# Gate stage of a PEER layer: two of four weighted one-hot rows on GpSimd, none on ScalarE

## Chip, cores and metric

The kernel runs on one core of a Trainium2 chip. The metric is the device time of one execution in microseconds (us). Engines are named as in the profile: PE is TensorE (matmuls; PEld are its weight loads), DVE is VectorE, ACT is ScalarE, POOL is GpSimd, SP is SyncE, which here only starts DMAs. All numbers are float32.

## What is computed

The reference is one inference step of a two-layer trunk. Each layer mixes tokens (pooling, dilated attention, RWKV-7) and then applies PEER, a mixture of 128 x 128 single-neuron experts. There are T = 576 tokens of width 1024. The part that matters here is the end of PEER's routing:

```
    s_top, j = lax.top_k(cand, PEER_TOPK)
    eidx = jnp.take_along_axis(cidx, j, axis=-1)
    gate = jax.nn.softmax(s_top, axis=-1)
...
        h = jax.nn.gelu(jnp.einsum('td,thkd->thk', xs, u[es], ...), approximate=False)
        return jnp.einsum('thk,thkd->td', gs * h, v[es].astype(jnp.float32)).astype(x.dtype)
```

Every token picks 8 heads x 16 = 128 experts, each with a gate. An expert's number is i1 * 128 + i2. The kernel does not gather experts: it builds a dense matrix of gates (for each token, 128 x 128, mostly zero) and multiplies all experts densely in the stage that follows.

## The kernel before

The program is a chain of stages; within a stage the five engines run their own instruction lists and meet at semaphores. Each of the two layers runs `norm_transpose`, `project`, `rotate`, the two attentions, `rwkv`, `mix_out`, then `norm_transpose`, `route`, `gates` and `experts`. The change is in `gates` (from L1984), which runs twice, from about 887 us and from about 3501 us of the span.

`route` leaves three tiles with the 128 picks of a token along the partitions and tokens along the columns: `i1T`, `i2T` (the two halves of an expert's number) and `gT` (the gates). For one token the gate matrix is a product of two one-hot matrices: a2[pick, j] = (j == i2) and a1[pick, i] = gate * (i == i1), contracted over the picks on TensorE into PSUM.

The 576 tokens are 9 units (`NU`) of 64 tokens (`UNIT`); a unit is 16 batches (`NB`) of 4 tokens (`TB`). Tiles `g_a1` and `g_a2` (both shown as `g_a` in the profile) have four slots, one batch each; the PSUM tile `g_ps` has four banks, one batch each. Per batch:

- VectorE waits for a free slot (`slots_free`), makes all four a2 rows in one TENSOR_TENSOR (L2023, 128x512) and a1 rows 1, 2 and 3 with one TENSOR_SCALAR each (L2028, 128x128: compare `iota` with `i1T`, multiply by `gT`, both scalars being one value per partition). Then it counts up `hot`. After batch 9 of each unit it also makes the low part of an expert tile (L2017, 128x2048).
- ScalarE makes a1 row 0 in two steps: |iota - i1| (L2090) and relu(g - g * that) (L2096), then counts up `act_hot`. It does this for batch b + 1 just before it waits for the matmuls of batch b (`made`) and moves their bank to `g_stage` (L2125). After batch 3 it also does a GELU (L2104) and the rounding of an expert tile (L2109), after batch 11 another GELU.
- TensorE waits for `hot`, `act_hot` and a free bank (`banks_free`), does the four matmuls of the batch (L2064; eight records), and from unit 1 on six matmuls of the "early" expert product (L228 to L230, `early`), then waits for its own `made` and frees the slot.
- SyncE stores a finished unit to `gate_matrix` (L2159), loads the next expert tile (L2146) and stores the early products (L2150).
- GpSimd has nothing to do in this stage.

Behind the last unit follow 96 early matmuls, and the stage ends when the last store has landed. `experts` begins then.

Of the kernel before, what the change touches and what calls it, by code (L numbers as in the profile page):

```python
# [29 lines left out]
F32 = mybir.dt.float32  # L30
# [3 lines left out]
ALU = mybir.AluOpType  # L34
# [3 lines left out]
P = 128  # L38
# [55 lines left out]
def sbuf(nc, name, shape, dt):  # L94
    return nc.sbuf_tensor(f"{name}_{next(_serial)}", shape, dt)
# [1888 lines left out]
def gates(nc, m, i1T, i2T, gT):  # L1984
# [2 lines left out]


    TB, BUFS = 4, 2
    ACT_TB = 1  # L1990
    NB = UNIT // TB
    assert EARLY_GATES == NU

# [4 lines left out]
    with ExitStack() as ctx:  # L1998
        a1 = ctx.enter_context(sbuf(nc, "g_a1", [P, 4, TB, P], F32))
        a2 = ctx.enter_context(sbuf(nc, "g_a2", [P, 4, TB, P], F32))  # L2000
        dist = ctx.enter_context(sbuf(nc, "g_dist", [P, 2, P], F32))
        ngT = ctx.enter_context(sbuf(nc, "g_minus", [P, TPAD], F32))
        gst = ctx.enter_context(sbuf(nc, "g_stage", [P, BUFS, NKEY, UNIT], F32))
        hst = ctx.enter_context(sbuf(nc, "g_h", [P, 2, EG, T], F32))
        ps = ctx.enter_context(psum(nc, "g_ps", [P, 4, TB, P], F32))
        hp = ctx.enter_context(psum(nc, "g_hp", [P, EG, 2, 512], F32))
        names = ["hot", "act_hot", "act_step", "slots_free", "made", "banks_free", "moved", "unit_free0", "unit_free1",
                 "u_in", "uh", "ul", "h_made", "gelud", "h_stored0", "h_stored1"]
        with stage(nc, *names) as (block, s):
            unit_free = (s.unit_free0, s.unit_free1)  # L2010
# [2 lines left out]
            @block.vector  # L2013
            def _(dve):
                def low(f, j):
                    dve.wait_ge(s.uh, f + 1)
                    nc.vector.tensor_tensor(m.u_lo[j][:], m.u_raw0[:], m.u_hi[j][:].bitcast(F32),  # L2017
                                            ALU.subtract).then_inc(s.ul, 1)

                def unit(w, j):  # L2020
                    for b in range(NB):
                        dve.wait_ge(s.slots_free, w * NB + (b + 1))
                        nc.vector.tensor_tensor(a2[:, b % 4], m.iota[:].unsqueeze(1).to_broadcast([P, TB, P]),  # L2023
                                                i2T[:, bass.ds(w * UNIT + b * TB, TB)].unsqueeze(2)
                                                .to_broadcast([P, TB, P]), ALU.is_equal)
                        for n in range(ACT_TB, TB):
                            t = bass.ds(w * UNIT + (b * TB + n), 1)
                            ins = nc.vector.tensor_scalar(a1[:, b % 4, n, :], m.iota[:], i1T[:, t], gT[:, t],  # L2028
                                                          ALU.is_equal, ALU.mult)
                        ins.then_inc(s.hot, 1)  # L2030
                        if b == 9:
                            low(w, j)

                unit(0, buf(0))
                with dve.Fori(0, (NU - 1) // 2) as i:
                    unit(i * 2 + 1, buf(1))
                    unit(i * 2 + 2, buf(0))
                low(NU, buf(NU))

            @block.tensor  # L2040
            def _(pe):
                def early(f, j, b):

                    e, half = b // 8, (b // 4) % 2
                    t = slice(half * HALF, (half + 1) * HALF)
                    c = slice(e * P, (e + 1) * P)
                    if b == 0:
                        pe.wait_ge(s.ul, f + 1)
                    if b % 8 == 0:
                        pe.wait_ge(s.gelud, f * EG + (e + 1))  # L2050
                    for k in range(2 * (b % 4), 2 * (b % 4) + 2):
                        ins = three_passes(nc, hp[:, e, half, 0:HALF], m.u_hi[j][:, k, c], m.u_lo[j][:, k, c],
                                           m.x_hi[:, k, t], m.x_lo[:, k, t], k == 0, k == KD - 1)
                    if b % 8 == 7:
                        ins.then_inc(s.h_made, 1)

                def unit(w, f=None, j=0):
                    for b in range(NB):
                        q = b % 4
                        pe.wait_ge(s.hot, w * NB + (b + 1))  # L2060
                        pe.wait_ge(s.act_hot, w * NB + (b + 1))
                        pe.wait_ge(s.banks_free, w * NB + (b + 1))
                        for n in range(TB):
                            ins = nc.tensor.matmul(ps[:, q, n, :], a2[:, q, n, :], a1[:, q, n, :],  # L2064
                                                   start=True, stop=True)
                        ins.then_inc(s.made, 1)

                        if f is not None:
                            early(f, j, b)
                        pe.wait_ge(s.made, w * NB + (b + 1))  # L2070
                        pe.sem_inc(s.slots_free, 1)  # L2071

                pe.sem_inc(s.slots_free, 4)
                pe.sem_inc(s.gelud, EG)
                unit(0)
                with pe.Fori(0, (NU - 1) // 2) as i:
                    for j in range(2):
                        unit(i * 2 + (j + 1), i * 2 + j, buf(j))
                for b in range(NB):
                    early(NU - 1, buf(NU - 1), b)  # L2080

            @block.scalar
            def _(act):
                def hot(batch, slot):

                    act.wait_ge(s.slots_free, batch + 1)
                    if batch:
                        act.wait_ge(s.act_hot, batch)
                    for j in range(ACT_TB):
                        nc.scalar.activation(dist[:, j, :], m.iota[:], ACT.Abs,  # L2090
                                             bias=i1T[:, batch * TB + j:batch * TB + j + 1], scale=-1.0
                                             ).then_inc(s.act_step, 1)
                    for j in range(ACT_TB):
                        t = slice(batch * TB + j, batch * TB + j + 1)
                        act.wait_ge(s.act_step, batch * ACT_TB + (j + 2))
                        ins = nc.scalar.activation(a1[:, slot, j, :], dist[:, j, :], ACT.Relu, bias=gT[:, t],  # L2096
                                                   scale=ngT[:, t])
                    ins.then_inc(s.act_hot, 1)

                def gelu(f, e):  # L2100
                    act.wait_ge(s.h_made, f * EG + e + 1)
                    if f >= 2:
                        act.wait_ge(h_stored[f % 2], 16 * (f // 2))
                    nc.scalar.activation(hst[:, f % 2, e, :].rearrange("p (a t) -> p a t", a=2),  # L2104
                                         hp[:, e, :, 0:HALF], ACT.Gelu).then_inc(s.gelud, 1)

                def high(f):
                    act.wait_ge(s.u_in, 16 * (f + 1))
                    nc.scalar.activation(m.u_hi[buf(f)][:], m.u_raw0[:], ACT.Copy).then_inc(s.uh, 1)  # L2109

                act.sem_inc(s.banks_free, 4)
                for k in range(BUFS):
                    act.sem_inc(unit_free[k], 16)
                nc.scalar.activation(ngT[:], gT[:], ACT.Copy, scale=-1.0).then_inc(s.act_step, 1)
                act.wait_ge(s.act_step, 1)
                hot(0, 0)
                for w in range(NU):
                    k = w % BUFS
                    act.wait_ge(unit_free[k], 16 * (w // BUFS) + 16)
                    for b in range(NB):  # L2120
                        batch = w * NB + b
                        if batch + 1 < NU * NB:
                            hot(batch + 1, (b + 1) % 4)
                        act.wait_ge(s.made, batch + 1)
                        nc.scalar.activation(gst[:, k, :, b * TB:(b + 1) * TB],  # L2125
                                             ps[:, b % 4].rearrange("p t i -> p i t"), ACT.Copy
                                             ).then_inc(s.banks_free, 1)
                        if b == 3:
                            if w >= 2:
                                gelu(w - 2, 1)  # L2130
                            high(w)
                        if b == 11 and w >= 1:
                            gelu(w - 1, 0)
                    act.wait_ge(s.banks_free, (w + 1) * NB + 4)
                    act.sem_inc(s.moved, 1)
                gelu(NU - 2, 1)
                high(NU)
                gelu(NU - 1, 0)
                gelu(NU - 1, 1)

            @block.sync
            def _(sp):
# [580 lines left out]
```

## Time and profile before

| | |
|---|---|
| median of three runs | 5258.46 us (5258.14 to 5266.38) |
| span of the profiled execution, first to last instruction | 5254.7 us |
| busy: TensorE, VectorE, ScalarE, GpSimd | 4763.7, 3114.3, 1674.3, 359.2 us |
| the gate stage, both layers | about 2 x 275 us |

The span is that of one profiled execution; the page gives no other time for it, and the runs read 3.8 us more than the span. Busy time is an average over stages with different limits, so the share of an engine over the whole span tells little of the gate stage. The rows of that stage are in a section of their own below. A wait for several semaphores is put down to the one that came last by the profile, which can name the wrong engine.

### The profile page before, as it was taken

What the parts mean: (1) busy time and instruction counts of PE and PEld (TensorE: products, weight loads), DVE (VectorE), ACT (ScalarE), POOL (GpSimd) and SP (SyncE); (2) the same over time, 40 slices, a digit from 0 to 9 for tenths busy, and PEclk for the clock granted to TensorE, in tenths of its full rate; (3) what the DMA queues carried; (4) which work ended last, traced back from release to release, by engine and by line L of the source; (5) the groups of instructions that cost most, each with busy time, mean ns of one, the idle gap of its engine ahead of it and who ended that gap; (6) DMA issues with size and microseconds to landing.
All of it is one profiled execution on the core that took longest, in us unless ns stands there. A gap on an engine that the chain in (4) does not pass through costs nothing. (4 is left out here: it accounts for less than half of the span.)

```text
span 5254.7 us, 99504 instructions
## 1 busy us (share of the span) xinstructions
PE 4763.7 (91%) x39436; PEld 4576.9 (87%) x39436; DVE 3114.3 (59%) x6332; ACT 1674.3 (32%) x2572; POOL 359.2 (7%) x196
## 2 busy tenths in 40 slices
PE   7777796999999999999887768969999999999998
PEld 7656695989999999999885557959899999999998
DVE  3555488865555555547735554888655555555577
ACT  2332223863222222222123322238622222222222
POOL 0200153000000000000002001530000000000000
PEclk9978898999999999999988788989999999999999
DMA  2330121674333333325323311216733333333353
GB/s 94 106 154 9 75 96 39 206 212 163 117 117 117 117 125 130 120 106 181 127 79 125 123 41 47 92 64 193 224 138 117 126 130 119 117 117 117 112 193 122
DMA packets 390914, 631.78 MB, mean 120 GB/s; under 512 B 29208, under 2 KB 327728, under 8 KB 348848
## 3 DMA queue, kind: packets, MB, share of 16 engines
q1 hardware_dynamic: 388688, 620.75, 33.5%
q10 hardware_dynamic: 2016, 8.26, 0.4%
q8 instruction: 128, 2.10, 0.2%
q14 instruction: 82, 0.67, 0.0%
HBM read 526.53 MB, written 152.36 MB: 129 GB/s over the span
## 5 line engine op out<-in xcount | busy, mean ns | idle before, releaser
L228 PE MATMUL ex_op<-ex_ah,ex_vl 128*128 128x288 f32 x3584 | 1062.6, 296 | 7.6 <-DVE ex_acc L2364 6.4
L230 PE MATMUL ex_op<-ex_ah,ex_vh 128*128 128x288 f32 x3584 | 1058.2, 295 | 0.0
L229 PE MATMUL ex_op<-ex_al,ex_vh 128*128 128x288 f32 x3584 | 1057.2, 295 | 0.0
L2364 DVE TENSOR_TENSOR ex_acc<-ex_acc,ex_op 128x576 f32<-128x576 f32 x896 | 673.0, 754 | 547.5 <-PE ex_op L230 540.5
L228 PE MATMUL ex_hp<-x_hi,ex_ul 128*128 128x288 f32 x3072 | 906.8, 295 | 17.2 <-PEq L122 17.2
L230 PE MATMUL ex_hp<-x_hi,ex_uh 128*128 128x288 f32 x3072 | 907.3, 295 | 0.0
L229 PE MATMUL ex_hp<-x_lo,ex_uh 128*128 128x288 f32 x3072 | 906.5, 295 | 0.0
L228 PEld LDWEIGHTS ex_op<-ex_ah,ex_vl 128*128 128x128 f32 x3584 | 673.4, 188 | 15.1 <-DVE ex_acc L2364 15.1
L230 PEld LDWEIGHTS ex_op<-ex_ah,ex_vh 128*128 128x128 f32 x3584 | 673.5, 188 | 0.0
L229 PEld LDWEIGHTS ex_op<-ex_al,ex_vh 128*128 128x128 f32 x3584 | 673.2, 188 | 0.0
L2313 ACT ACTIVATE ex_vh<-ex_v 128x2048 fp32r<-128x2048 f32 x128 | 245.6, 1919 | 1139.7 <-PE ex_op L230 859.9
L228 PEld LDWEIGHTS ex_hp<-x_hi,ex_ul 128*128 128x128 f32 x3072 | 578.3, 188 | 17.8 <-issue 17.6
L229 PEld LDWEIGHTS ex_hp<-x_lo,ex_uh 128*128 128x128 f32 x3072 | 578.2, 188 | 0.0
L230 PEld LDWEIGHTS ex_hp<-x_hi,ex_uh 128*128 128x128 f32 x3072 | 578.2, 188 | 0.0
L2367 DVE TENSOR_TENSOR ex_a<-ex_a,ex_g 128x576 f32<-128x576 f32 x192 | 145.7, 759 | 633.9 <-ACT ex_a L2327 633.4
L2327 ACT ACTIVATE ex_a<-ex_hp 128x576 f32<-128x576 f32 x192 | 125.0, 651 | 798.9 <-PE ex_hp L230 798.9
L2064 PE MATMUL g_ps<-g_a,g_a 128*128 128x128 f32 x2304 | 320.2, 284 | 46.8 <-DVE g_a L2028 25.7
L2064 PEld LDWEIGHTS g_ps<-g_a,g_a 128*128 128x128 f32 x2304 | 295.2, 198 | 58.4 <-DVE g_a L2028 44.4
L2356 DVE TENSOR_TENSOR ex_vl<-ex_v,ex_vh 128x2048 fp32r<-128x2048 f32 x128 | 292.5, 2285 | 0.0
L2023 DVE TENSOR_TENSOR g_a<-iota,i2T 128x512 f32<-128x512 f32 x288 | 198.5, 689 | 81.0 <-PEq L2071 67.3
L2028 DVE TENSOR_SCALAR g_a<-iota,i1T,gT 128x128 f32<-128x128 f32 x864 | 246.2, 342 | 0.0
L2351 DVE TENSOR_TENSOR ex_ul<-ex_u,ex_uh 128x2048 fp32r<-128x2048 f32 x94 | 214.8, 2285 | 17.9 <-ACT ex_uh L2307 17.9
(418 smaller groups left out, 8787.3 us busy)
## 6 DMA issues: line engine op xcount, KB each, us to landing
ex_u<-in_peer_uT SPq DMA_DIRECT2D x128, 1024.0 KB, 7.6
ex_v<-in_peer_v SPq DMA_DIRECT2D x128, 1024.0 KB, 6.8
gate_matrix<-g_stage SPq DMA_DIRECT2D x18, 4096.0 KB, 15.9
ex_g<-gate_matrix SPq DMA_DIRECT2D x128, 576.0 KB, 5.0
dec_k<-in_cache_kT SPq DMA_DIRECT2D x16, 1536.0 KB, 10.8
dec_v<-in_cache_v SPq DMA_DIRECT2D x16, 1536.0 KB, 8.0
out_s_k<-in_cache_k_kept SPq DMA_DIRECT2D x128, 190.5 KB, 6.2
out_s_v<-in_cache_v_kept SPq DMA_DIRECT2D x128, 190.5 KB, 6.3
```

The source lines that it names most:

```text
L228: nc.tensor.matmul(out, w_lo, x_hi, start=first, stop=False)
L229: nc.tensor.matmul(out, w_hi, x_lo, start=False, stop=False)
L230: return nc.tensor.matmul(out, w_hi, x_hi, start=False, stop=last)
L2023: nc.vector.tensor_tensor(a2[:, b % 4], m.iota[:].unsqueeze(1).to_broadcast([P, TB, P]), i2T[:, bass.ds(w * UNIT + b * TB, TB)].unsqueeze( ...
L2028: ins = nc.vector.tensor_scalar(a1[:, b % 4, n, :], m.iota[:], i1T[:, t], gT[:, t], ALU.is_equal, ALU.mult)
L2064: ins = nc.tensor.matmul(ps[:, q, n, :], a2[:, q, n, :], a1[:, q, n, :], start=True, stop=True)
L2313: nc.scalar.activation(v_hi[:, j], v_raw[:, j], ACT.Copy).then_inc(s.vh, 1)
L2327: nc.scalar.activation(a_raw[:, e, :].rearrange("p (a t) -> p a t", a=2), hp[:, e, :, 0:HALF], ACT.Gelu).then_inc(s.gelud, 1)
L2351: nc.vector.tensor_tensor(u_lo[j][:], u_raw[j][:], u_hi[j][:].bitcast(F32), ALU.subtract).then_inc(s.ul, 1)
L2356: nc.vector.tensor_tensor(v_lo[:, j], v_raw[:, j], v_hi[:, j].bitcast(F32), ALU.subtract).then_inc(s.vl, 1)
L2364: nc.vector.tensor_tensor(a, a, o[:, :, 0:HALF], ALU.add).then_inc(s.added, 1)
L2367: nc.vector.tensor_tensor(a_raw[:, e, :].rearrange("p (u t) -> p u t", u=NU), h.rearrange("p (u t) -> p u t", u=NU), gb[:, j, :, e, :], AL ...
```

## The change

GpSimd, idle in this stage, makes a1 rows 0 and 1 of every batch; VectorE makes rows 2 and 3 in place of 1 to 3; ScalarE makes none. GpSimd's semaphore `pool_hot` takes the place of `act_hot` in TensorE's wait. GpSimd runs over all 144 batches and waits only for a free slot. ScalarE's helper `hot`, its tiles `dist` and `ngT` and the instruction that fills `ngT` are gone. The instruction on GpSimd is the same as VectorE's.

```diff
-    ACT_TB = 1
+    POOL_TB = 2
...
-                        for n in range(ACT_TB, TB):
+                        for n in range(POOL_TB, TB):
                             t = bass.ds(w * UNIT + (b * TB + n), 1)
                             ins = nc.vector.tensor_scalar(a1[:, b % 4, n, :], m.iota[:], i1T[:, t], gT[:, t],
                                                           ALU.is_equal, ALU.mult)
...
-                        pe.wait_ge(s.act_hot, w * NB + (b + 1))
+                        pe.wait_ge(s.pool_hot, w * NB + (b + 1))
...
-                        if batch + 1 < NU * NB:
-                            hot(batch + 1, (b + 1) % 4)
                         act.wait_ge(s.made, batch + 1)
...
+            @block.gpsimd
+            def _(pool):
+                for batch in range(NU * NB):
+                    pool.wait_ge(s.slots_free, batch + 1)
+                    for n in range(POOL_TB):
+                        t = slice(batch * TB + n, batch * TB + n + 1)
+                        ins = nc.gpsimd.tensor_scalar(a1[:, batch % 4, n, :], m.iota[:], i1T[:, t], gT[:, t],
+                                                      ALU.is_equal, ALU.mult)
+                    ins.then_inc(s.pool_hot, 1)
```

The order of instructions on ScalarE at the start of the stage, before (`g_a_387` is a1, `g_stage` the unit's result in SBUF):

```order
L2114 ACTIVATE g_minus<-gT 128x640
L2090 ACTIVATE g_dist<-iota,i1T 128x128
L2096 ACTIVATE g_a_387<-g_dist,gT,g_minus 128x128
L2090 ACTIVATE g_dist<-iota,i1T 128x128
L2096 ACTIVATE g_a_387<-g_dist,gT,g_minus 128x128
L2125 ACTIVATE g_stage<-g_ps 128x128x4
```

and now (`ex_uh` is the rounded expert tile, `g_h` takes the GELU):

```order
L2102 ACTIVATE g_stage<-g_ps 128x128x4 x4
L2091 ACTIVATE ex_uh<-ex_u 128x2048
L2102 ACTIVATE g_stage<-g_ps 128x128x4 x16
L2091 ACTIVATE ex_uh<-ex_u 128x2048
L2102 ACTIVATE g_stage<-g_ps 128x128x4 x8
```

The two instructions per batch that stood between the evictions are gone. The order on GpSimd from the end of `route` on, now; before, the two branches stood next to each other with nothing of this stage between:

```order
L1919 TENSOR_TENSOR rt_picked<-rt_picked 128x2x320
L120 UNCONDITIONAL_BRANCH
L2118 UNCONDITIONAL_BRANCH
L2124 ISA
L2124 TENSOR_SCALAR g_a_387<-iota,i1T,gT 128x128 x288
L120 UNCONDITIONAL_BRANCH
```

GpSimd has 288 new instructions per layer.

## Rows read from the trace of the kernel before

**Rows 1.** The page: busy time, share of the span and instructions of each engine.

```profile
PE 4763.7 (91%) x39436; PEld 4576.9 (87%) x39436; DVE 3114.3 (59%) x6332; ACT 1674.3 (32%) x2572; POOL 359.2 (7%) x196
```

**Rows 2.** Stretches of the gate stage: length, PE, PEld, DVE, ACT, POOL busy, PEclk, DMA share, GB/s.

```profile
887.00:920.00 33.00, 24.40 (x129) 21.26 (x130) 29.29 (x78) 25.50 (x52) 0.00 (x0) 0.74 0.18 64
920.00:1146.00 226.00, 214.00 (x1755) 211.56 (x1755) 195.13 (x508) 195.30 (x401) 0.00 (x0) 1.00 0.70 204
```

**Rows 3.** Timeline of TensorE: start us, us, engine, line, what, xcount [idle before <-releaser].

```profile
919.84 1.13 PE L2064 MATMUL g_ps<-g_a,g_a 128*128 128x128 f32 x8 [0.52 <-DVE g_a L2028]
...
954.32 1.05 PE L2064 MATMUL g_ps<-g_a,g_a 128*128 128x128 f32 x8
...
956.00 1.05 PE L2064 MATMUL g_ps<-g_a,g_a 128*128 128x128 f32 x8
...
959.26 1.13 PE L2064 MATMUL g_ps<-g_a,g_a 128*128 128x128 f32 x8 [1.41 <-DVE g_a L2028]
...
1148.86 1.05 PE L2064 MATMUL g_ps<-g_a,g_a 128*128 128x128 f32 x8
```

**Rows 4.** Timeline of ScalarE, around the stall that ends at 959.26.

```profile
955.41 0.60 ACT L2125 ACTIVATE g_stage<-g_ps 128x512 f32<-128x512 f32 x1 [0.27 <-PE g_ps L2064]
955.90 0.64 ACT L2104 ACTIVATE g_h<-g_hp 128x576 f32<-128x576 f32 x1
956.43 1.92 ACT L2109 ACTIVATE ex_uh<-ex_u 128x2048 fp32r<-128x2048 f32 x1
958.24 0.40 ACT L2090 ACTIVATE g_dist<-iota,i1T 128x128 f32<-128x128 f32 x1
958.67 0.49 ACT L2096 ACTIVATE g_a<-g_dist,gT,g_minus 128x128 f32<-128x128 f32 x1
```

**Rows 5.** Timeline of VectorE in the same unit.

```profile
939.80 0.68 DVE L2023 TENSOR_TENSOR g_a<-iota,i2T 128x512 f32<-128x512 f32 x1
940.41 0.85 DVE L2028 TENSOR_SCALAR g_a<-iota,i1T,gT 128x128 f32<-128x128 f32 x3
941.18 0.68 DVE L2023 TENSOR_TENSOR g_a<-iota,i2T 128x512 f32<-128x512 f32 x1
...
957.91 0.85 DVE L2028 TENSOR_SCALAR g_a<-iota,i1T,gT 128x128 f32<-128x128 f32 x3
```

**Rows 6.** Timeline of VectorE in two stages where GpSimd also works.

```profile
238.28 1.22 DVE L619 TENSOR_TENSOR att_s<-att_s,att_stat 128x1024 f32<-128x1024 f32 x1
...
243.73 3.66 DVE L619 TENSOR_TENSOR att_s<-att_s,att_stat 128x1024 f32<-128x1024 f32 x1
...
654.06 0.24 DVE L1660 CAST rt_idxf<-rt_idx 128x160 bf16<-128x160 uint32 x1
...
692.61 1.67 DVE L1660 CAST rt_idxf<-rt_idx 128x160 bf16<-128x160 uint32 x1
```

**Rows 7.** Timeline of GpSimd in the same two stages.

```profile
213.72 1.04 POOL L437 COPY pool_xp<-proj 128x1024 f32<-128x1024 f32 x1 [9.44 <-DMA pool_w<-in_pool_w]
214.70 0.42 POOL L439 COPY pool_xs<-proj 128x64 f32<-128x64 f32 x2
...
238.39 1.38 POOL L454 TENSOR_TENSOR pool_ss<-pool_ts 64x128 f32<-64x128 f32 x1
...
241.33 0.41 POOL L454 TENSOR_TENSOR pool_ss<-pool_ts 64x128 f32<-64x128 f32 x1
...
243.67 2.63 POOL L461 TENSOR_TENSOR pool_diff<-pool_diff,proj 128x1152 f32<-128x1152 f32 x1
...
689.46 4.72 POOL L1903 TENSOR_TENSOR rt_wl<-rt_w,rt_wh 128x1024 fp32r<-128x1024 f32 x2 [5.65 <-ACT rt_wh L1871]
```

**Rows 8.** GpSimd's groups by form: what, xcount, busy us, mean ns, idle before.

```profile
L1903 POOL TENSOR_TENSOR rt_wl<-rt_w,rt_wh 128x1024 fp32r<-128x1024 f32 x28 | 66.3, 2392 | 63.1 <-ACT rt_wh L1871 63.1
...
L928 POOL COPY rw_heads<-pair_ones 128x2 f32<-128x2 f32 x6 | 3.2, 566 | 0.1
```

**Rows 9.** VectorE's groups by form, same columns.

```profile
L2017 DVE TENSOR_TENSOR ex_ul<-ex_u,ex_uh 128x2048 fp32r<-128x2048 f32 x20 | 45.7, 2285 | 16.1 <-ACT ex_uh L2109 16.1
```

More of the change, by code:

```diff
@@ L2000, in gates @@
         a2 = ctx.enter_context(sbuf(nc, "g_a2", [P, 4, TB, P], F32))
-        dist = ctx.enter_context(sbuf(nc, "g_dist", [P, 2, P], F32))
-        ngT = ctx.enter_context(sbuf(nc, "g_minus", [P, TPAD], F32))
         gst = ctx.enter_context(sbuf(nc, "g_stage", [P, BUFS, NKEY, UNIT], F32))
@@ L2006, in gates @@
         hp = ctx.enter_context(psum(nc, "g_hp", [P, EG, 2, 512], F32))
-        names = ["hot", "act_hot", "act_step", "slots_free", "made", "banks_free", "moved", "unit_free0", "unit_free1",
+        names = ["hot", "pool_hot", "slots_free", "made", "banks_free", "moved", "unit_free0", "unit_free1",
                  "u_in", "uh", "ul", "h_made", "gelud", "h_stored0", "h_stored1"]
@@ L2083, in _ @@
             def _(act):
[L2084 to L2098, printed above, removed]
                 def gelu(f, e):
@@ L2113, in _ @@
                     act.sem_inc(unit_free[k], 16)
-                nc.scalar.activation(ngT[:], gT[:], ACT.Copy, scale=-1.0).then_inc(s.act_step, 1)
-                act.wait_ge(s.act_step, 1)
-                hot(0, 0)
                 for w in range(NU):
```

## The prediction

> **What bounds the kernel now.** I read the page first. TensorE is busy for 91% of the span and GpSimd for 7% [rows 1], so work taken from VectorE or ScalarE pays only where TensorE waits for them, and GpSimd has room by its busy time. Next come the stretches of the gate stage, which runs once per layer: in 226 us of it TensorE works 214.0, VectorE 195.1, ScalarE 195.3 and GpSimd nothing [rows 2]. Three engines are close to each other there, so the timeline decides.
>
> TensorE passes from one batch to the next in 956.00 - 954.32 = 1.68 us when nothing holds it [rows 3]. From the first batch of unit 1 (919.84) to the last of unit 8 (1148.86) there are 127 such steps: 229.0 us, where 127 x 1.68 would be 213.4. So 15.7 us per layer are lost to stalls, and a unit of 16 batches takes 16 x 229.0 / 127 = 28.85 us in place of 26.9. One stall ends at 959.26. The row names VectorE as its cause [rows 3], but VectorE's rows for that batch end at 957.91 + 0.85 = 958.76 [rows 5], and ScalarE's at 958.67 + 0.49 = 959.16 [rows 4]: ScalarE did the GELU (0.64) and the 1.92 us rounding of an expert tile first, and it makes its row only one batch ahead. It was ScalarE. VectorE has slack: flat out, its batch takes 941.18 - 939.80 = 1.38 us [rows 5], under 1.68, and it runs up to four slots ahead.
>
> **The change part by part.**
>
> *ScalarE loses two instructions per batch.* They are the 0.40 and the 0.49 [rows 4]. What is left is the eviction at 0.60 per batch, with the GELUs and the rounding. TensorE then waits for ScalarE only through the four PSUM banks, 3 x 1.68 = 5.0 us of slack against 0.60 + 0.64 + 1.92 = 3.2 [rows 4]. This removes the 15.7 us per layer, if nothing new takes their place. Both layers together: 31 us at most; I count 30.
>
> *VectorE loses one of three TENSOR_SCALARs.* Three take 0.85 us reported; between the start of the first and the start of the next batch lie 941.18 - 940.41 = 0.77, so one costs 0.77 / 3 = 0.26. VectorE's batch falls from 1.38 to about 1.11 (the 0.61 of the TENSOR_TENSOR and two at 0.25). In itself that is hidden: VectorE was not the engine waited for. It matters as room for what comes next.
>
> *GpSimd gains two TENSOR_SCALARs per batch*, 288 a layer, behind one wait on the slots and in front of TensorE's wait. The trace has none of that kind on GpSimd. From below: COPY takes 0.21 for 64 elements and 1.04 for 1024, so 0.27 for 128 [rows 7], with one input and no arithmetic. From above: a two-input instruction of 128 elements, 0.41 [rows 7], plus a further small instruction such as the copy of 2 elements at 0.57 [rows 8], 0.98. The nearest row is the 0.41: it has as many elements and one arithmetic operation, on half the partitions; on all 128 the two-input form costs (2.39 - 0.41) / 896 = 2.2 ns per further element [rows 8]. Here are two operations and two per-partition scalars to fetch, and the 0.57 shows that the fixed part alone can be that long. I take 0.55 and keep 0.27 and 0.98.
>
> By itself 2 x 0.55 = 1.1 us fits under 1.68. But GpSimd and VectorE get in each other's way. A GpSimd instruction that takes 0.41 alone took 1.38 beside a VectorE TENSOR_TENSOR of 1.22 that had started just before it, and ended 0.27 after it: 239.77 against 239.50 [rows 6, 7]. The other way round, a VectorE instruction of the same form (1.22 alone) took 3.66 beside one of 2.63 on GpSimd, and ended 1.09 after it [rows 6, 7]. So they run one after the other, and only 0.13 us at the start overlap. The CAST, with a single input, is held as well: 0.24 alone, 1.67 within GpSimd's 689.46 + 4.72 [rows 6, 7]. VectorE's work here is a TENSOR_TENSOR with both inputs in SBUF and one-input TENSOR_SCALARs from SBUF to SBUF, the two kinds seen held.
>
> Say a GpSimd instruction takes p. It holds VectorE for p - 0.14. VectorE's next instruction starts 0.08 before the one ahead ends (0.69 reported, 0.61 to the next start) and wants the memory 0.13 after its own start, so its delay is d = p - 0.14 - 0.05 = p - 0.19, twice a batch. A unit on VectorE is then 16 x (1.11 + 2d) + 2.20 for the low part of the expert tile (2.285 reported [rows 9]) + d for the GpSimd instruction before it = 20.0 + 33d. With p = 0.55, d = 0.36: 31.9 us a unit, over TensorE's 26.9, so VectorE sets the pace and nothing of ScalarE's gain is seen. Units 1 to 8: 8 x (31.9 - 28.85) = 24.4 us a layer. Unit 0 took about 31 (from 888.9 to 919.8) and becomes 31.9: +1. Two layers: 2 x 25.4 = 51 us, of which I take 50.
>
> *The rest.* The ngT copy and two tiles go: under 1 us a layer. DMAs, SP's queue and the expert stage are as they were. The waits of TensorE keep their number; what is late next in my case is VectorE's row set, with GpSimd's close by.
>
> A page of the Trainium skill speaks for the change: GPSIMD Engine Reference, section Engine selection, calls one-input work on GpSimd roughly line rate. The COPY's 0.86 ns per element agrees; by it p would be near 0.27 and the time that of rival 1. Its section Performance pitfalls for Q7 kernels speaks against: each small read command costs about 102 cycles that do not overlap with the last; if each scalar is one, p would be an estimated 0.27 + 2 x 0.085 = 0.44, just under break-even. No row of before shows such a fetch.
>
> **The sum.** The profiled execution has a span of 5254.7 us; the runs' median is 5258.46, 3.8 above. The sum against the span is +50, so the runs should read 5258.5 + 50 = 5308. A measurement of this kernel tells about 0.2% (10.5 us) from no change.
>
> **The rivals.**
> 1. *Short GpSimd instructions: faster.* The unit is TensorE's as soon as 20.0 + 33d is under 26.9, d = 0.21, p = 0.40. Then all stalls go: 5258.5 - 30 = 5228. At p = 0.44 the unit is 28.3 and 9 us of gain are left. For it: the COPY rate, the 0.41 row itself, 0% of GpSimd used. Against: two operations and two scalars. 0.32.
> 2. *Balance.* Break-even is 20.0 + 33d = 28.85, p = 0.46. From 0.44 to about 0.48 the gain on ScalarE and the loss on VectorE cancel: 5250 to 5268. 0.10.
> 3. *Forecast:* p from 0.48 to 0.75, 5270 to 5425 (p = 0.7: unit 36.8, +139). 0.37.
> 4. *Long GpSimd instructions:* p over 0.75. At 0.98 d = 0.79, the unit 46.1, 2 x (8 x 17.2 + 15) = +305: 5564. Also TensorE would be busy only 26.9 of 46: in unit 0, where it was busy 24.4 of 33, the granted clock was 0.74 [rows 2], so the lower level could come back and make it worse. 0.20.
> 5. VectorE's TENSOR_SCALARs are not held, or GpSimd only gets the leftovers: this would halve d and move cases 3 and 4 towards 1; I have it in the 0.32.
>
> That the change does not do what it says is excluded by the order: GpSimd has the 288 instructions and ScalarE none. The little that is left, 0.01, is slower by something unseen.
>
> **How the numbers follow.** Faster is rival 1, 0.32; same is rival 2, 0.10; slower the rest, 0.58. The range starts under rival 1, 5226, and goes to p = 0.84 (unit 41.5, +222), 5480; beyond lies about half of rival 4. The likeliest case alone spans 5270 to 5425.
>
> **What would show it.** Right: in the gate stage VectorE's TENSOR_TENSOR well over 0.69 on average, its idle time behind TensorE gone, TensorE waiting for VectorE or GpSimd in most batches, about 31 to 32 us between the gate-matrix stores. GpSimd's start-to-start spacing gives p. ScalarE waits for TensorE only. Wrong: VectorE still at 0.69 and 0.34, TensorE's pitch 1.68 throughout and 27 us per unit (rival 1), or GpSimd busy all the time with VectorE idle between (rival 4 through GpSimd's own rate).

## The result, and the profile after

Four runs of the changed kernel read 5312.8 us in the median (5309.6 to 5317.9), beside 5258.3 for the kernel before. The ratio is 1.0105, 95% interval 1.0093 to 1.0117: slower by 54 us. The profiled execution has a span of 5307.8 us.

The page of the changed kernel: busy time by engine, then three of its groups (what, xcount, busy us, mean ns of one, idle time of the engine before them and what ended it).

```profile
PE 4785.9 (90%) x39436; PEld 4589.9 (86%) x39436; DVE 3064.4 (58%) x6044; ACT 1447.5 (27%) x1994; POOL 931.3 (18%) x772
...
L2124 POOL TENSOR_SCALAR g_a<-iota,i1T,gT 128x128 f32<-128x128 f32 x576 | 573.5, 1009 | 16.4 <-PEq L2071 16.4
...
L2062 PE MATMUL g_ps<-g_a,g_a 128*128 128x128 f32 x2304 | 336.6, 292 | 68.1 <-DVE g_a L2026 43.8
...
L2021 DVE TENSOR_TENSOR g_a<-iota,i2T 128x512 f32<-128x512 f32 x288 | 205.5, 714 | 183.4 <-PEq L2069 169.4
```

The page of the kernel before has the last of these groups as:

```profile
L2023 DVE TENSOR_TENSOR g_a<-iota,i2T 128x512 f32<-128x512 f32 x288 | 198.5, 689 | 81.0 <-PEq L2071 67.3
```

Against [rows 1] TensorE's busy time hardly moved and GpSimd's rose from 359 to 931 us. 576 new instructions take 1.009 us each on average. VectorE's TENSOR_TENSOR went from 0.689 to 0.714 only, and VectorE now idles 183 us ahead of it (81 before), most of that until TensorE frees a slot. So VectorE is not what became slow.

SyncE's timeline has the store of every unit. Its first and last issue in the first layer, before and after:

```profile
920.03 0.40 SPq L2159 DMA_DIRECT2D gate_matrix<-g_stage  x1
...
1150.62 0.39 SPq L2159 DMA_DIRECT2D gate_matrix<-g_stage  x1
```

```profile
922.89 0.41 SPq L2146 DMA_DIRECT2D gate_matrix<-g_stage  x1
...
1177.48 0.39 SPq L2146 DMA_DIRECT2D gate_matrix<-g_stage  x1
```

Before, eight units took 230.6 us, 28.8 each; now 254.6, 31.8 each. That is 3.0 x 16 = 48 us in both layers together. The first unit's store comes 2.9 later, and something near that is added in each layer: 48 + 2 x 2.9 = 54 us, the whole difference.

The gate stage in stretches (length, then PE, PEld, DVE, ACT, POOL busy, granted TensorE clock, DMA share, GB/s):

```profile
887.00:920.00 33.00, 21.75 (x116) 18.89 (x117) 23.95 (x53) 10.05 (x15) 32.53 (x32) 0.74 0.18 64
920.00:1170.00 250.00, 229.75 (x1747) 220.20 (x1746) 174.22 (x386) 97.14 (x148) 250.00 (x252) 0.97 0.64 185
```

GpSimd is busy 250.0 of 250.0 us. VectorE, at 174, has more idle time than it had in [rows 2]. The same shows in the timelines, here of part of one unit. GpSimd, single instructions:

```profile
934.09 0.97 POOL L2124 TENSOR_SCALAR g_a<-iota,i1T,gT 128x128 f32<-128x128 f32 x1
...
935.05 3.15 POOL L2124 TENSOR_SCALAR g_a<-iota,i1T,gT 128x128 f32<-128x128 f32 x1
...
938.19 0.79 POOL L2124 TENSOR_SCALAR g_a<-iota,i1T,gT 128x128 f32<-128x128 f32 x1
...
945.16 0.96 POOL L2124 TENSOR_SCALAR g_a<-iota,i1T,gT 128x128 f32<-128x128 f32 x1
...
946.11 0.79 POOL L2124 TENSOR_SCALAR g_a<-iota,i1T,gT 128x128 f32<-128x128 f32 x1
```

VectorE:

```profile
934.74 2.28 DVE L2015 TENSOR_TENSOR ex_ul<-ex_u,ex_uh 128x2048 fp32r<-128x2048 f32 x1
936.94 0.68 DVE L2021 TENSOR_TENSOR g_a<-iota,i2T 128x512 f32<-128x512 f32 x1
937.54 0.74 DVE L2026 TENSOR_SCALAR g_a<-iota,i1T,gT 128x128 f32<-128x128 f32 x2
940.18 0.69 DVE L2021 TENSOR_TENSOR g_a<-iota,i2T 128x512 f32<-128x512 f32 x1 [1.90 <-PEq L2069]
...
944.64 0.73 DVE L2021 TENSOR_TENSOR g_a<-iota,i2T 128x512 f32<-128x512 f32 x1 [0.48 <-PEq L2069]
```

and TensorE's batches:

```profile
934.21 1.13 PE L2062 MATMUL g_ps<-g_a,g_a 128*128 128x128 f32 x8
...
938.30 1.63 PE L2062 MATMUL g_ps<-g_a,g_a 128*128 128x128 f32 x8 [2.17 <-DVE g_a L2026]
...
945.02 1.05 PE L2062 MATMUL g_ps<-g_a,g_a 128*128 128x128 f32 x8
...
946.71 1.05 PE L2062 MATMUL g_ps<-g_a,g_a 128*128 128x128 f32 x8
```

GpSimd's instruction takes 0.79 us, 0.77 to the next start, when nothing is in its way. Beside VectorE's TENSOR_TENSOR at 944.64 it takes 0.97. The one at 935.05 takes 3.15: it meets the low part of an expert tile (934.74, 2.28 us) and also the TENSOR_TENSOR right behind that (936.94), and ends only at 938.20. A batch of two alone would be 1.55; the one from 945.16 takes 1.72 (its two start 0.95 apart, and 0.78 follow), against TensorE's 946.71 - 945.02 = 1.69. After the 3.15 us there is nothing to catch up with: TensorE stands still for 2.17, and its next batch takes 1.63 in place of 1.05 to 1.13. The row names VectorE as the cause. But VectorE starts a batch only when a slot is free, four batches on, and the batch that TensorE does at 938.30 is the one whose slot VectorE waits for until 940.18. Counted from the start of the stage it is the 24th, and VectorE had made its rows for it by 931.12. What ended at 938.20, 0.1 us before TensorE went on, is GpSimd's instruction of 3.15 us.

### The profile page after: what moved, and what is told of

The parts are those of the page before. It is cut to its first block and busy times, and to the rows that moved or that the text cites. A ratio compares the mean times of both kernels' runs of the same rounds, so it can differ in the third digit from the quotient of the medians.

```text
span 5307.8 us, 98690 instructions
## 1 busy us (share of the span) xinstructions
PE 4785.9 (90%) x39436; PEld 4589.9 (86%) x39436; DVE 3064.4 (58%) x6044; ACT 1447.5 (27%) x1994; POOL 931.3 (18%) x772
## 5 line engine op out<-in xcount | busy, mean ns | idle before, releaser
L2124 POOL TENSOR_SCALAR g_a<-iota,i1T,gT 128x128 f32<-128x128 f32 x576 | 573.5, 1009 | 16.4 <-PEq L2071 16.4
L2062 PE MATMUL g_ps<-g_a,g_a 128*128 128x128 f32 x2304 | 336.6, 292 | 68.1 <-DVE g_a L2026 43.8
```

The source lines that it names most:

```text
L2124: ins = nc.gpsimd.tensor_scalar(a1[:, batch % 4, n, :], m.iota[:], i1T[:, t], gT[:, t], ALU.is_equal, ALU.mult)
```

## Experiments

Two theories. **A**: GpSimd's own time per row, and what VectorE's instructions hold it up, set the pace; VectorE is hardly held. **B**, the prediction's: each GpSimd instruction holds VectorE for its length less 0.19 us, and VectorE sets the pace. The diffs are against the changed kernel unless the text says otherwise. Each ratio is to the kernel before on the same chip.

### e1: GpSimd one row, VectorE three

```diff
-    POOL_TB = 2
+    POOL_TB = 1
```

> GpSimd makes one row of a batch, VectorE three, ScalarE none. Theory A (GpSimd's own rate bounds the changed kernel: 0.77 us per row alone and 0.95 to 1.3 beside VectorE's TENSOR_TENSOR, two rows 1.73 or more against TensorE's 1.68): with one row GpSimd needs at most 1.3 of 1.68 us and falls off the path; VectorE 1.38 a batch is also under it, ScalarE is not waited for; a unit takes 27 us, 30 us under the kernel before: 5228. Theory B (that of the prediction: each GpSimd instruction holds VectorE for its length less 0.19 us): one of 0.77 adds 0.58 to 1.38, VectorE 1.96 a batch, unit 33.9, 5258 + 16 x 5 = 5340.

Measured: 5229.4 us, ratio 0.9946 (0.9929 to 0.9962). Theory A's number. First the stretch from 920 to 1146 us, then VectorE, then two instructions of GpSimd:

```profile
920.00:1146.00 226.00, 224.57 (x1849) 223.74 (x1847) 197.59 (x499) 101.28 (x154) 181.11 (x123) 1.00 0.75 216
```

```profile
956.83 0.68 DVE L2021 TENSOR_TENSOR g_a<-iota,i2T 128x512 f32<-128x512 f32 x1
957.43 0.91 DVE L2026 TENSOR_SCALAR g_a<-iota,i1T,gT 128x128 f32<-128x128 f32 x3
958.20 0.68 DVE L2021 TENSOR_TENSOR g_a<-iota,i2T 128x512 f32<-128x512 f32 x1
```

```profile
953.45 3.44 POOL L2124 TENSOR_SCALAR g_a<-iota,i1T,gT 128x128 f32<-128x128 f32 x1 [0.37 <-PEq L2069]
...
956.88 1.38 POOL L2124 TENSOR_SCALAR g_a<-iota,i1T,gT 128x128 f32<-128x128 f32 x1
```

TensorE works 224.6 of 226 us. VectorE runs flat out in the second fence, and its batch still takes 958.20 - 956.83 = 1.37 us, as in [rows 5] (the 0.91 for its 0.85 is only a later end reported for the third; the starts are as far apart as before). GpSimd gets through one instruction in that time: 1.38 for its 0.79. So it is GpSimd that is held. Theory B, which gave 5340, falls.

### e2: VectorE all four rows

```diff
-    POOL_TB = 2
+    POOL_TB = 0
...
-                        pe.wait_ge(s.pool_hot, w * NB + (b + 1))
...
-            @block.gpsimd
```

> VectorE makes all four rows, neither GpSimd nor ScalarE any. Both theories: VectorE 1.38 + 0.26 = 1.64 a batch, a unit 16 x 1.64 + 2.2 = 28.4 us against 28.85 before and 26.9 of TensorE: 0.45 x 16 = 7 us less in units 1 to 8, and about 2.5 less in each unit 0 (31 before), so 5258 - 12 = 5246. It says what taking ScalarE's row away is worth when VectorE has to make it. If ScalarE was not what TensorE waited for before, the time is above the kernel before, since VectorE has more to do: 5265 or more.

Measured: 5242.7 us, ratio 0.9968 (0.9956 to 0.9979), 3 us from what was expected.

```profile
920.00:1146.00 226.00, 216.97 (x1775) 214.13 (x1775) 226.00 (x649) 99.05 (x152) 0.00 (x0) 1.00 0.71 205
```

VectorE is busy 226.0 of 226.0: it is the bound, and even so the kernel is faster than the kernel before, where ScalarE made a row.

### e3: the low part replaced by a MEMSET

```diff
-                    nc.vector.tensor_tensor(m.u_lo[j][:], m.u_raw0[:], m.u_hi[j][:].bitcast(F32),
-                                            ALU.subtract).then_inc(s.ul, 1)
+                    nc.vector.memset(m.u_lo[j][:].bitcast(F32), 0.0).then_inc(s.ul, 1)
```

> The changed kernel, with the low part of the expert tile in this stage not computed but set to zero by a VectorE MEMSET of the same size, which reads nothing from SBUF. Theory A: once a unit the two-input TENSOR_TENSOR of 2.28 us holds one GpSimd instruction for 2.2 us (3.15 us in place of 0.79 to 0.97); GpSimd has no slack to make that up. Without it a unit is 2.2 us shorter, 16 x 2.2 = 35 us: 5313 - 35 = 5278, or a few us less if the granted clock no longer drops behind the stall; GpSimd's longest instruction is 1.3 us. Rival (the stall is VectorE's own 2.2 us of work, and GpSimd merely waits for slots): the MEMSET takes nearly as long, so the time stays within 8 us of 5313.

Measured: 5302.3 us, ratio 1.0082 (1.0065 to 1.0099): 10 us less, near neither number.

```profile
936.07 1.76 DVE L2015 MEMSET ex_ul<- 128x2048 f32 x1 [0.37 <-issue]
```

```profile
935.92 0.79 POOL L2123 TENSOR_SCALAR g_a<-iota,i1T,gT 128x128 f32<-128x128 f32 x1
...
936.70 2.43 POOL L2123 TENSOR_SCALAR g_a<-iota,i1T,gT 128x128 f32<-128x128 f32 x1
```

The MEMSET takes 1.76 us, and GpSimd's instruction beside it 2.43 where it had taken 3.15. So a MEMSET, which reads nothing, holds GpSimd too, and the experiment did not take the holding away as meant; it shortened it by 0.7 us a unit, and 0.7 x 16 = 11 us is what the time fell. That speaks for GpSimd's total as the price, one to one, but the run cannot part it from VectorE's own 0.5 us less work. e1 does.

### e4: what GpSimd's instruction costs alone

```diff
+                pool.wait_ge(s.ul, NU + 1)
+                for n in range(4):
+                    nc.gpsimd.tensor_scalar(a1[:, n, 0, :], m.iota[:], i1T[:, n:n + 1], gT[:, n:n + 1],
+                                            ALU.is_equal, ALU.mult)
...
```

> The changed kernel with 20 extra GpSimd instructions behind its last batch, in which VectorE has nothing to do: four each of TENSOR_SCALAR with two scalars from memory and two operations (128 elements), with one scalar from memory and one operation, with an immediate and one operation, with two scalars and two operations on 2 elements, and the same on 512 elements. The results are not used. Start-to-start spacings: the first 0.77 us if the spacing seen in the changed kernel is GpSimd's own rate (theory A), 0.4 to 0.55 if it was still contention (the prediction's estimate). If the price is fetching scalars, the third is near 0.25, the second near 0.5 and the one of 2 elements near 0.6; if it is the arithmetic per element, the one of 2 elements is near 0.2 and the one of 512 over 2 us.

GpSimd's groups, with VectorE idle (xcount, busy us, mean ns of one, idle before):

```profile
L2139 POOL TENSOR_SCALAR g_a<-iota,i1T,gT 128x512 f32<-128x512 f32 x3 | 6.2, 2101 | 0.0
L2129 POOL TENSOR_SCALAR g_a<-iota,i1T,gT 128x128 f32<-128x128 f32 x4 | 3.1, 798 | 8.3 <-DVE ex_ul L2015 8.3
L2132 POOL TENSOR_SCALAR g_a<-iota,i1T 128x128 f32<-128x128 f32 x4 | 2.4, 610 | 0.0
L2134 POOL TENSOR_SCALAR g_a<-iota 128x128 f32<-128x128 f32 x4 | 2.0, 540 | 0.0
L2136 POOL TENSOR_SCALAR g_a<-iota,i1T,gT 128x2 f32<-128x2 f32 x4 | 1.5, 390 | 0.0
```

0.80 us (0.77 to the next start) with two scalars and two operations; 0.61 with one of each; 0.54 with an immediate; 0.39 for 2 elements; 2.10 for 512. An element costs 0.41 / 126 = 3.3 ns (0.80 against 0.39), and 512 elements by that 2.07. The 512 and the 0.54 with no scalar to fetch fit the arithmetic per element; the 0.39 for two elements, twice what I put, is a fixed part besides. The second scalar with its multiplication costs 0.19. The 0.77 of the changed kernel is GpSimd's own rate, where the prediction had 0.55.

### e5: the kernel before, ScalarE two batches ahead

This diff is against the kernel before.

```diff
                 hot(0, 0)
+                hot(1, 1)
...
-                        if batch + 1 < NU * NB:
-                            hot(batch + 1, (b + 1) % 4)
+                        if batch + 2 < NU * NB:
+                            hot(batch + 2, (b + 2) % 4)
```

> The kernel before, with ScalarE making its row two batches ahead in place of one; nothing else differs. If the 15.7 us per layer come from ScalarE's lead of one batch (its own rows end 0.4 us after VectorE's in the stall at 959.26), a lead of two covers 1.68 us more than the 1.6 us stalls, a unit takes 27 us and the time is 5258 - 30 = 5228, with GpSimd idle. If it was VectorE, as the row of TensorE names it, nothing changes: 5258.

Measured: 5226.0 us, ratio 0.9938 (0.9920 to 0.9955).

```profile
920.00:1146.00 226.00, 225.10 (x1856) 224.37 (x1857) 200.22 (x518) 198.09 (x412) 0.00 (x0) 1.00 0.74 212
```

TensorE 225.1 of 226 us against 214.0 in [rows 2]. ScalarE does the same work, a little earlier. The stalls of the kernel before were ScalarE's lead of one batch, although TensorE's rows name VectorE; and the whole gain that the change could have had is there without GpSimd.

### e6 and e8: one row each on ScalarE and GpSimd

e6 is the kernel before with one of VectorE's three rows on GpSimd, e8 the same with ScalarE two batches ahead.

> The kernel before, with one of VectorE's three rows moved to GpSimd: ScalarE one (one batch ahead), GpSimd one, VectorE two. Theory A: TensorE's stalls behind ScalarE stay and GpSimd with one row is hidden, so the time stays near 5258 (5250 to 5262). Theory B (GpSimd holds VectorE by 0.58 a row): VectorE 1.11 + 0.58 = 1.69 a batch, unit 16 x 1.69 + 2.8 = 29.8, 5258 + 16 = 5274.

> ScalarE one row, two batches ahead; GpSimd one; VectorE two. All three engines are under 1.68 us a batch, so TensorE is never waited on: 5226, the same as with ScalarE's lead of two alone and as with GpSimd one and VectorE three (within 0.1%). If it were lower than both by more than 5 us, the first unit, in which TensorE runs at its lower clock, would be what the extra room buys. If the one-batch lead was not the cause in the run with one row each (5263), it stays at 5263.

Measured: e6 5263.6, ratio 1.0008 (0.9998 to 1.0018); e8 5230.2, ratio 0.9938 (0.9921 to 0.9954). With the short lead ScalarE's stalls stay although VectorE has a row less: TensorE works 212.7 of the 226 us from 920 in e6. With the long one it works 225.6 of them in e8, and none of the three engines is waited for. e1, e5 and e8 cannot be told apart by their times, so more room on VectorE buys nothing in the first unit either.

### e7: GpSimd's rows without the multiplication

This kernel leaves the gates out of GpSimd's rows, so only its time is of use.

```diff
-                        ins = nc.gpsimd.tensor_scalar(a1[:, batch % 4, n, :], m.iota[:], i1T[:, t], gT[:, t],
-                                                      ALU.is_equal, ALU.mult)
+                        ins = nc.gpsimd.tensor_scalar(a1[:, batch % 4, n, :], m.iota[:], i1T[:, t], None,
+                                                      ALU.is_equal)
```

> The changed kernel, but GpSimd's two rows are made with the comparison alone, without the multiplication by the gate (one scalar from memory and one operation, 0.58 us alone by the price run, against 0.77). Theory A (GpSimd's own rate plus what it is held by VectorE bounds the stage): two rows cost 1.17 alone, 0.30 beside VectorE as in the changed kernel, 1.47 a batch; with the 2.35 us it is held once a unit that is 25.9 us a unit, under TensorE's 26.9, so the stage returns to TensorE's pace: 5228, 85 us under the changed kernel. Rival (VectorE's work or the number of instructions and waits, not the length of GpSimd's, sets the pace): within 15 us of 5313.

Measured: 5256.3 us, ratio 0.9990 (0.9980 to 0.9999): 57 us under the changed kernel (60 by the two ratios) by making GpSimd's instruction 0.19 us shorter and touching nothing else. The rival falls, since it allowed 15. But some 25 us of what theory A gave are missing.

```profile
938.86 0.60 POOL L2124 TENSOR_SCALAR g_a<-iota,i1T 128x128 f32<-128x128 f32 x1
...
939.44 1.12 POOL L2124 TENSOR_SCALAR g_a<-iota,i1T 128x128 f32<-128x128 f32 x1
```

```profile
939.40 0.69 DVE L2021 TENSOR_TENSOR g_a<-iota,i2T 128x512 f32<-128x512 f32 x1 [0.42 <-PEq L2069]
940.01 0.65 DVE L2026 TENSOR_SCALAR g_a<-iota,i1T,gT 128x128 f32<-128x128 f32 x2
```

The second instruction (939.44) is caught by the TENSOR_TENSOR that began 0.04 earlier and the TENSOR_SCALARs behind it: 1.12 in place of 0.60. Held time is 0.52 a batch, where I had carried over 0.30 from the changed kernel. The batch is 1.68, just TensorE's, so again nothing is left to make up the 2.1 us of the low part.

### e9: who is held

```diff
+                    nc.vector.tensor_reduce(red[:, n:n + 1], m.iota[:], X, ALU.add)
+                    nc.vector.tensor_tensor(a2[:, n % 4], m.iota[:].unsqueeze(1).to_broadcast([P, TB, P]),
+                                            i2T[:, 0:TB].unsqueeze(2).to_broadcast([P, TB, P]),
+                                            ALU.is_equal).then_inc(s.v_done, 1)
...
+                    if n < 3:
+                        ins = nc.gpsimd.tensor_scalar(a1[:, n, 0, :], m.iota[:], i1T[:, n:n + 1], gT[:, n:n + 1],
+                                                      ALU.is_equal, ALU.mult)
...
+                    else:
+                        ins = nc.gpsimd.tensor_tensor(a1[:, n - 6], m.iota[:].unsqueeze(1).to_broadcast([P, TB, P]),
+                                                      i2T[:, 0:TB].unsqueeze(2).to_broadcast([P, TB, P]), ALU.mult)
```

> The changed kernel with nine trials behind its last unit. In each, GpSimd starts one instruction and VectorE at the same time a TENSOR_REDUCE of 128 elements (one input) and then a TENSOR_TENSOR of 512 with two inputs, 0.69 us alone, so that it finds GpSimd's instruction under way. Three trials with GpSimd's TENSOR_SCALAR of 128 elements, three with TENSOR_SCALAR of 512, three with a two-input TENSOR_TENSOR of 512. The prediction held that VectorE waits to the end of GpSimd's instruction in every case: 1.0 to 1.2, 2.2 to 2.5 and 1.3 to 1.6 us. If a TENSOR_SCALAR on GpSimd has the memory only for a short last part, as the changed kernel's rows say (VectorE 0.69 to 0.83 there), the first three stay under 0.85 with GpSimd's own stretched instead, and those of TENSOR_TENSOR are held as before.

VectorE's TENSOR_TENSORs of four of the nine trials, and GpSimd's instructions of the same:

```profile
1188.70 0.68 DVE L2044 TENSOR_TENSOR g_a<-iota,i2T 128x512 f32<-128x512 f32 x1
...
1194.45 0.68 DVE L2044 TENSOR_TENSOR g_a<-iota,i2T 128x512 f32<-128x512 f32 x1
...
1197.41 0.97 DVE L2044 TENSOR_TENSOR g_a<-iota,i2T 128x512 f32<-128x512 f32 x1
...
1201.12 1.43 DVE L2044 TENSOR_TENSOR g_a<-iota,i2T 128x512 f32<-128x512 f32 x1
```

```profile
1188.56 1.32 POOL L2144 TENSOR_SCALAR g_a<-iota,i1T,gT 128x128 f32<-128x128 f32 x1 [0.17 <-POOL g_a L2144]
...
1194.32 2.60 POOL L2147 TENSOR_SCALAR g_a<-iota,i1T,gT 128x512 f32<-128x512 f32 x1 [0.17 <-POOL g_a L2147]
1197.09 2.07 POOL L2147 TENSOR_SCALAR g_a<-iota,i1T,gT 128x512 f32<-128x512 f32 x1 [0.17 <-POOL g_a L2147]
...
1200.97 1.04 POOL L2150 TENSOR_TENSOR g_a<-iota,i2T 128x512 f32<-128x512 f32 x1 [0.62 <-DVE g_a L2044]
```

In all three trials with the TENSOR_SCALAR of 128, VectorE takes 0.68 to 0.69 and GpSimd 1.32 for its 0.79, although it had started 0.13 to 0.14 us before. With the TENSOR_TENSOR of 1.04 it is VectorE that takes 1.43, three times in three: this is the case of [rows 6, 7], from which the prediction drew its rule. The TENSOR_SCALAR of 512 lies between: twice GpSimd is stretched (2.60), once, when it started 0.32 before, VectorE is (0.97) and GpSimd not. Even then VectorE was done 0.78 before GpSimd, so it was not held to the end.

Three trials at one distance between the starts do not say that VectorE is never held. In the changed kernel's own trace there is a pair at the same distance that went the other way, VectorE 0.84 and GpSimd 0.79:

```profile
1150.74 0.84 DVE L2021 TENSOR_TENSOR g_a<-iota,i2T 128x512 f32<-128x512 f32 x1 [0.37 <-PEq L2069]
```

```profile
1150.61 0.79 POOL L2124 TENSOR_SCALAR g_a<-iota,i1T,gT 128x128 f32<-128x128 f32 x1
```

The trace has 288 such TENSOR_TENSORs, and it sorts by how long after a GpSimd instruction's start they began. In 21 cases it was 0.02 to 0.12 us: VectorE took 0.69 to 0.73, and GpSimd 1.29 to 1.33. In 69 cases, all but three of them from 0.14 to 0.26, VectorE took 0.72 to 0.90 and was done 0.98 after GpSimd's start each time, with GpSimd at 0.79. In 155 cases it was 0.29 or more and both took their usual time. The other 43 mostly met a GpSimd instruction that was already held. So a TENSOR_SCALAR on GpSimd does hold VectorE, but for 0.21 us at most and not for its length, and e9's trials lie on the edge between the first two groups.

### e10: VectorE's TENSOR_TENSOR last in the batch

```diff
-                        nc.vector.tensor_tensor(a2[:, b % 4], m.iota[:].unsqueeze(1).to_broadcast([P, TB, P]),
...
+                        ins = nc.vector.tensor_tensor(a2[:, b % 4], m.iota[:].unsqueeze(1).to_broadcast([P, TB, P]),
```

> The changed kernel with VectorE's order within a batch turned round: the two TENSOR_SCALARs first, the TENSOR_TENSOR of 512 last. The work of every engine is the same. In the changed kernel GpSimd takes 1.85 us a batch, 1.55 of it its own and 0.30 held by VectorE, and both start a batch on the same free slot, so when GpSimd is held depends on what VectorE does then. If the holding is a matter of phase, the other order changes it: at best GpSimd's unit is 16 x 1.55 + 2.35 = 27.2 us and the time 5263 - 27 = 5236, at worst 0.53 a batch (as in the run with one operation) and 16 x 2.08 + 2.35 = 35.6, 5313 + 59 = 5372. If instead each TENSOR_TENSOR costs GpSimd the same wherever it comes, it stays within 10 us of 5313. I think it most likely slightly better, 5290.

Measured: 5331.7 us, ratio 1.0137 (1.0120 to 1.0154): 19 us above the changed kernel (17 by the ratios), with the same instructions on every engine. My guess of 5290 was wrong in sign.

```profile
936.39 0.66 DVE L2023 TENSOR_SCALAR g_a<-iota,i1T,gT 128x128 f32<-128x128 f32 x2 [0.86 <-PEq L2069]
936.91 0.68 DVE L2025 TENSOR_TENSOR g_a<-iota,i2T 128x512 f32<-128x512 f32 x1
```

```profile
936.18 0.79 POOL L2124 TENSOR_SCALAR g_a<-iota,i1T,gT 128x128 f32<-128x128 f32 x1
...
936.95 1.30 POOL L2124 TENSOR_SCALAR g_a<-iota,i1T,gT 128x128 f32<-128x128 f32 x1
```

The instruction that begins with the TENSOR_TENSOR takes 1.30, the other 0.79: 2.06 a batch in this stretch. How long GpSimd is held depends on when VectorE's instructions fall within GpSimd's, and the order of VectorE's work alone moves the kernel by 19 us.

## Why the prediction was right, and where it was not

The time was right, 5308 against 5312.8, and the mechanism behind it was not: two errors cancelled, and that was luck. Of the signs that the prediction named for itself, the 31 to 32 us between stores came (31.8); a TENSOR_TENSOR well over 0.69 and the end of VectorE's idle time did not.

- *ScalarE is what TensorE waited for, not VectorE as the row says; worth 30 us.* Right. e5 takes 32 us off by ScalarE's lead alone, e1 32.
- *VectorE's batch falls from 1.38 to 1.11 and this is hidden.* Right: in the changed kernel VectorE waits for slots. The price of a row on VectorE, 0.26, was tested by e2, which came within 3 us of the time worked out from it.
- *GpSimd's TENSOR_SCALAR at 0.55.* Too low; it is 0.77. The row of 0.41 it was taken from has one operation, and I added little for the second and for the scalars. e4: 0.39 for two elements, 3.3 ns per further element. The 0.57 of [rows 8], which I took for a fixed part, was misread: it is the mean of six that took 0.18 to 1.20 us, and the two of 1.20 ran beside a TENSOR_TENSOR of 1.16 on VectorE, so they were themselves held. The upper bound of 0.98 held the 0.77.
- *"It holds VectorE for p - 0.14", twice a batch.* This is the step that failed. The rule came from TENSOR_TENSORs on GpSimd, for which e9 confirms it. A TENSOR_SCALAR on GpSimd held VectorE's TENSOR_TENSOR by little: 0.714 against 0.689 on average and 0.21 at most in the changed kernel, nothing flat out (e1) or in the trials (0.68), where the rule gave 0.58 twice a batch for an instruction of 0.77. The holding went mostly the other way, and I had not priced that: I took 2 x 0.55 as fitting under 1.68 and never added to it what VectorE does to GpSimd, though [rows 7] had 1.38 for 0.41.
- *The unit of 20.0 + 33d.* Wrong with it. With the measured 0.77 it would have given 39 us a unit and 5440. The sum that holds is GpSimd's: 16 x 2 x 0.77 = 24.7 alone, 2.4 held in the instruction that meets the low part, and the rest of the 31.8, 4.7 or 0.30 a batch, held by VectorE's batches. The last term is what is left over, not a price that could be given ahead: e7 had 0.52 and e10 moved it by its order.
- *Rival 4* had p over 0.75 and, in the list of what would show me wrong, "GpSimd busy all the time with VectorE idle between". That is what the rows show; its price of up to 5564 was that of the wrong holding. Rival 2's break-even moved from 0.46 to about 0.58 (e7, at 5256).

## What to carry to other kernels

When work goes to GpSimd, ask for its own time per instruction with that very operation and shape, then add what VectorE's instructions beside it hold it up in one period (here TENSOR_TENSORs with two inputs, and the MEMSET of e3), and compare the sum with the period, not with its share of the span. A row that names an engine as the cause of a stall can be checked in a minute against the end times of all the engines that the wait covers; here the cure for the stalls before the change was one more batch of lead on ScalarE, 32 us faster with no work moved. And an engine that just fits a period cannot pay back a single long hold-up: it needs slack as well as buffers.

## What the runs showed of the hardware

- GpSimd's TENSOR_SCALAR with two per-partition scalars and two operations: 0.38 us plus about 3.3 ns an element, 0.80 at 128; with one scalar and one operation 0.61 at 128 elements (e4).
- VectorE and GpSimd hold each other up, and which of them waits depends on the instruction on GpSimd and on how far apart the two start. A TENSOR_TENSOR on GpSimd that started 0.16 us earlier held VectorE's until it was done itself (1.43 for 0.68, e9). A TENSOR_SCALAR of 128 elements was itself held when VectorE's TENSOR_TENSOR began up to 0.12 us after it, held VectorE by 0.03 to 0.15 us when that began 0.14 to 0.26 after it (0.21 in three cases at 0.08), and neither was held from 0.29 on (the changed kernel's trace). The Trainium skill (SBUF — State Buffer, section Who interferes with whom) calls the shared ports an exclusive lock and says that the order of issue decides who blocks. By that rule the prediction's holding would have been right; the rows agree for GpSimd's TENSOR_TENSOR and disagree for its TENSOR_SCALAR, which came first and waited, or held VectorE for a part of its 0.79 us only. A reading that fits, not shown by any row directly, is that the TENSOR_SCALAR comes to memory only a little after its start, and is done with it long before its end.
- A MEMSET on VectorE held GpSimd as well (2.43 for 0.79).
- With VectorE flat out, GpSimd finished one instruction per batch of VectorE: 1.38 for 0.79 beside a batch of 1.37 (e1).
- TensorE's granted clock from 920 to 1146 us was 1.00 before [rows 2] and 0.97 in the changed kernel. Behind the stall of 2.17 us it was 0.50 from 938.9 to 942.1, its level of 1.2 GHz, and the batch there took 1.63 in place of 1.05 to 1.13. This is not where the 54 us come from: GpSimd was busy 250.0 of 250.0 us and waited for no slot, so TensorE had the time to spare. In e3 the clock was 1.00 from 920 to 1170, and the time fell by no more than what GpSimd was held less.
